# Diffusion trunk on 8 cores: order of the first loads, modulation by halves of the channels, first column group by groups of tokens

## The diff under test

The order of the first loads on the GpSimd queue is now `w_ada` 0 and 2, `f1w1` of the first column group, `w_ada` 1 and 3, `f1w3` of the first column group; x of groups 1 and 2 is loaded only once `w_ada` 3 (the fourth one loaded) is there. Blocks 0 and 2 are shift and scale of the first 512 channels, 1 and 3 of the other 512; each pair has its own PSUM bank, and its channels of group 0 are modulated when it is there. The products of the first column group go by token groups (four hidden blocks of group 0, then of 1, then of 2). Norm and modulation of groups 1 and 2 stand between these products on every engine: squares behind the silu of idx 1 and 4, the sums, the root, the scaling and the modulation behind idx 2 and 5.

```diff
@@ -228,7 +228,7 @@
         "pconst", "vconst",
-        "ad_in", "ad_si", "ada", "mod", "ad_mm", "ad_ev", "ad_tr", "ad_md",
+        "ad_in", "ad_si", "ada", "mod0", "mod", "ad_mm", "ad_ev", "ad_tr", "ad_md",
         "nsq", "nss", "nrt", "nrx", "hh",
@@ -527,6 +527,10 @@
+F1SEQ = [(fc, g) for g in range(3) for fc in range(4)] + [(fc, g) for fc in range(4, NFF) for g in range(3)]
 ADA_AT = {k: 3 + (k - 4) * 18 // 13 for k in range(4, 18)}
@@ -553,6 +557,9 @@
     Y.dma_start(out=T.gnorm[:], in_=I["g_norm"]).then_inc(S.ad_in, 16)
     c0 = 0
     for g in range(3):
+        if g == 1:
+            Y.wait_ge(S.aw0[3], 16)
         for x, o, n in xpieces(T, g, False):
             Y.dma_start(out=x[:].rearrange("p k n -> p (k n)"), in_=I["xT"][:, c0:c0 + KC * n]).then_inc(S.xld[g], 16)
             c0 += KC * n
@@ -621,14 +628,13 @@
-def pool_ffn_gate_load(k, run, w1, w3, cg):
+def pool_ffn_gate_load(k, run, src, cg, w):
     G, T, S = k.nc.gpsimd, k.T, k.S
     nc = 128 * CGS[cg]
-    for w, src in enumerate((w1, w3)):
-        slot, _ = RING[(run, cg, w)]
-        c0 = KC * 128 * CG0[cg]
-        G.dma_start(out=T.ring[slot][:, 0:KC * nc], in_=src[:, c0:c0 + KC * nc]).then_inc(S.wr[slot], 16)
+    slot, _ = RING[(run, cg, w)]
+    c0 = KC * 128 * CG0[cg]
+    G.dma_start(out=T.ring[slot][:, 0:KC * nc], in_=src[:, c0:c0 + KC * nc]).then_inc(S.wr[slot], 16)
 def pool_ada_load(k, b):
@@ -645,7 +651,9 @@
         if cg >= 2:
             G.wait_ge(S.h3, 3 * (CG0[cg - 2] + CGS[cg - 2]))
-        pool_ffn_gate_load(k, "ffn1", I["f1w1"], I["f1w3"], cg)
+        if cg:
+            pool_ffn_gate_load(k, "ffn1", I["f1w1"], cg, 0)
+            pool_ffn_gate_load(k, "ffn1", I["f1w3"], cg, 1)
         while ada < 18 and ADA_AT[ada] < CG0[cg] + CGS[cg]:
             pool_ada_load(k, ada)
@@ -669,7 +677,8 @@
         else:
             G.wait_ge(S.g4, 48)
-        pool_ffn_gate_load(k, "ffn2", I["f2w1"], I["f2w3"], cg)
+        pool_ffn_gate_load(k, "ffn2", I["f2w1"], cg, 0)
+        pool_ffn_gate_load(k, "ffn2", I["f2w3"], cg, 1)
         if cg == 1:
             G.wait_ge(S.x2, 16)
@@ -752,8 +761,11 @@
     G.affine_select(T.mneg[0][:], T.mneg[0][:], [[1, 128]], ALU.is_ge, NEG, base=0, channel_multiplier=-1).then_inc(S.pconst, 1)
     G.affine_select(T.mneg[1][:], T.mneg[1][:], [[-1, 128]], ALU.is_ge, NEG, base=0, channel_multiplier=1).then_inc(S.pconst, 1)
-    for b in range(4):
-        G.dma_start(out=T.gT[:, b * 4096:(b + 1) * 4096], in_=I["w_ada"][b]).then_inc(S.aw0[b], 16)
+    for i, b in enumerate((0, 2, 1, 3)):
+        G.dma_start(out=T.gT[:, b * 4096:(b + 1) * 4096], in_=I["w_ada"][b]).then_inc(S.aw0[i], 16)
+        if i % 2:
+            pool_ffn_gate_load(k, "ffn1", (I["f1w1"], I["f1w3"])[i // 2], 0, i // 2)
     pool_ffn1_loads(k)
     for b in range(4):
@@ -811,33 +823,33 @@
         E.matmul(ps[:, 0:n], T.onesb[:], sqv[:, 1, 0:n], start=False, stop=(i == 3)).then_inc(S.nss, 1)
-def pe_gate_products(k, cg, idx0, before):
+def pe_gate_products(k, i0, i1, before):
     T, S, E = k.T, k.S, k.nc.tensor
-    ncol = 128 * CGS[cg]
-    idx = idx0
-    for j in range(CGS[cg]):
-        for g, n in GROUPS:
-            before(idx)
-            for w in range(2):
-                slot, val = RING[("ffn1", cg, w)]
-                wv = kcview(T.ring[slot], ncol)
-                if j == 0 and g == 0:
-                    E.wait_ge(S.wr[slot], val)
-                ps = T.ps[2 * (idx % 3) + w]
-                for kc in range(KC):
-                    inst = E.matmul(ps[:, 0:n], wv[:, kc, j * 128:(j + 1) * 128], T.hh[:, g, kc, 0:n],
-                                    start=(kc == 0), stop=(kc == KC - 1))
-                inst.then_inc(S.h3 if w else S.h1, 1)
-            idx += 1
-        fc = CG0[cg] + j
-        for b in range(4, 18):
-            if ADA_AT[b] == fc - 1 and fc != 11:
-                pe_ada_turn(k, b)
-        for b in range(4, 18):
-            if ADA_AT[b] == fc:
-                pe_ada_rows(k, b)
-    return idx
+    for idx in range(i0, i1):
+        fc, g = F1SEQ[idx]
+        cg = max(c for c in range(6) if CG0[c] <= fc)
+        j = fc - CG0[cg]
+        before(idx)
+        for w in range(2):
+            slot, val = RING[("ffn1", cg, w)]
+            wv = kcview(T.ring[slot], 128 * CGS[cg])
+            if j == 0 and g == 0:
+                E.wait_ge(S.wr[slot], val)
+            ps = T.ps[2 * (idx % 3) + w]
+            for kc in range(KC):
+                inst = E.matmul(ps[:], wv[:, kc, j * 128:(j + 1) * 128], T.hh[:, g, kc, :], start=(kc == 0), stop=(kc == KC - 1))
+            inst.then_inc(S.h3 if w else S.h1, 1)
+        if idx == 2 or idx == 5:
+            pe_norm(k, (idx + 1) // 3, 512)
+        if g == 2:
+            for b in range(4, 18):
+                if ADA_AT[b] == fc - 1 and fc != 11:
+                    pe_ada_turn(k, b)
+            for b in range(4, 18):
+                if ADA_AT[b] == fc:
+                    pe_ada_rows(k, b)
 def pe_ada_rows(k, b):
@@ -868,14 +880,12 @@
 def pe_ffn1(k):
     T, S, E = k.T, k.S, k.nc.tensor
     g3 = T.gT[:, 0:11 * 1536].rearrange("p (f n) -> p f n", f=11)
-    idx, out = 0, 0
+    out = 0
     def before0(i):
-        if i == 0:
-            E.wait_ge(S.hh, 1)
-        elif i < 3:
-            E.wait_ge(S.hh, i + 1)
-        else:
+        if i in (0, 4, 8):
+            E.wait_ge(S.hh, i // 4 + 1)
+        if i >= 3:
             E.wait_ge(S.mul, i - 2)
     def before1(i):
@@ -886,8 +896,7 @@
             E.wait_ge(S.mul, i - 2)
     for hf in range(2):
-        for c in range(3):
-            idx = pe_gate_products(k, 3 * hf + c, idx, (before0, before1)[hf])
+        pe_gate_products(k, 33 * hf, 33 * hf + 33, (before0, before1)[hf])
         order = [(oc, g) for oc in range(8) for g in range(3)] if hf == 0 else [(oc, g) for g in range(3) for oc in range(8)]
         for n, (oc, g) in enumerate(order):
@@ -1344,19 +1353,18 @@
     E.wait_ge(S.vconst, 3)
     pe_norm(k, 0, 512)
-    pe_norm(k, 1, 512)
     scv = T.silu_c[:].rearrange("p (w kc) -> p kc w", w=2)
     E.wait_ge(S.ad_si, 1)
-    for b in range(4):
+    for i, b in enumerate((0, 2, 1, 3)):
         wv = kcview(T.gT[:, b * 4096:(b + 1) * 4096], 512)
-        E.wait_ge(S.aw0[b], 16)
+        E.wait_ge(S.aw0[i], 16)
         for j in range(4):
-            oc = b * 4 + j
+            c = 8 * (i % 2) + 2 * j
             for kc in range(KC):
-                inst = E.matmul(T.ps[0][:, 2 * oc:2 * oc + 2], wv[:, kc, j * 128:(j + 1) * 128], scv[:, kc, :],
+                inst = E.matmul(T.ps[i // 2][:, c:c + 2], wv[:, kc, j * 128:(j + 1) * 128], scv[:, kc, :],
                                 start=(kc == 0), stop=(kc == KC - 1))
-    inst.then_inc(S.ada, 1)
-    pe_norm(k, 2, 512)
+        if i % 2:
+            inst.then_inc(S.ada, 1)
     pe_ffn1(k)
     pe_mixer(k)
@@ -1411,12 +1419,20 @@
 def act_ffn1(k):
-    for fc in range(22):
-        for g in range(3):
-            act_silu(k, 3 * fc + g, 512)
-        for b in range(4, 18):
-            if ADA_AT[b] == fc:
-                act_ada(k, b)
+    T, S, A = k.T, k.S, k.nc.scalar
+    for idx, (fc, g) in enumerate(F1SEQ):
+        act_silu(k, idx, 512)
+        if idx in (1, 4):
+            n = (idx + 2) // 3
+            A.wait_ge(S.xld[n], (16, 32, 16)[n])
+            act_norm_squares(k, n, n, False)
+        if idx in (2, 5):
+            act_norm_root(k, (idx + 1) // 3, 512)
+        if g == 2:
+            for b in range(4, 18):
+                if ADA_AT[b] == fc:
+                    act_ada(k, b)
 def act_ffn2(k):
@@ -1649,10 +1665,9 @@
     A.wait_ge(S.ad_in, 48)
     A.activation(out=T.silu_c[:], in_=T.craw[:], func=AF.Silu).then_inc(S.ad_si, 1)
     A.wait_ge(S.vconst, 3)
-    for g in range(3):
-        A.wait_ge(S.xld[g], (16, 32, 16)[g])
-        act_norm_squares(k, g, g, False)
-        act_norm_root(k, g, 512)
+    A.wait_ge(S.xld[0], 16)
+    act_norm_squares(k, 0, 0, False)
+    act_norm_root(k, 0, 512)
     act_ffn1(k)
     for g in range(3):
         A.wait_ge(S.res, 24 + 8 * (g + 1))
@@ -1734,21 +1749,27 @@
     g3 = T.gT[:, 0:11 * 1536].rearrange("p (f n) -> p f n", f=11)
     out = 0
     for hf in range(2):
-        for f in range(11):
-            fc = 11 * hf + f
-            for g in range(3):
-                if hf == 1 and f == 0 and g == 0:
-                    V.wait_ge(S.o, 24)
-                dve_gated(k, 3 * fc + g, g3[:, f, g * 512:(g + 1) * 512], 512)
-            for b in range(4, 18):
-                if ADA_AT[b] == fc - 1 and f:
-                    dve_mods(k, b)
+        for idx in range(33 * hf, 33 * hf + 33):
+            fc, g = F1SEQ[idx]
+            f = fc - 11 * hf
+            if idx == 33:
+                V.wait_ge(S.o, 24)
+            dve_gated(k, idx, g3[:, f, g * 512:(g + 1) * 512], 512)
+            if idx in (2, 5):
+                n = (idx + 1) // 3
+                dve_norm_scale(k, n, n, False)
+                dve_norm_mod(k, n, n, 512, 0)
+            if g == 2:
```

(34 more changed lines are left out.)

## The program it belongs to

```python
def rmsnorm(x, g):
    xf = x.astype(jnp.float32)
    y = xf * lax.rsqrt(jnp.mean(xf * xf, axis=-1, keepdims=True) + EPS)
    return (y * g.astype(jnp.float32)).astype(x.dtype)

def adaln(cvec, w, b):
    m = jax.nn.silu(cvec) @ w + b
    return m.reshape(cvec.shape[0], N_MOD, D_MODEL)

def swiglu(h, w1, w3, w2):
    return (jax.nn.silu(h @ w1) * (h @ w3)) @ w2

# layer(), D_MODEL = 1024, D_FF = 2816
    hh = rmsnorm(x, g[0]) * (1 + m[1]) + m[0]
    x = x + 0.5 * m[2] * swiglu(hh, p['ffn1_w1'][l], p['ffn1_w3'][l], p['ffn1_w2'][l])
```

## The kernel as it stood

| | before |
|---|---|
| time, median of 3 runs | 1269.46 us |
| lowest and highest | 1268.4, 1423.45 us |
| the profiled execution's own time | 1268.41 us |
| its span on the slowest core (core 5) | 1267.3 us |
| spans of the 8 cores | 1246.7 to 1267.3 us |
| TensorE busy | 1114.7 us (88%) |
| VectorE, ScalarE busy | 462.9 us (37%), 386.5 us (30%) |
| chain that ended last | PE 69%, DMA 12%, ACT 7%, DVE 5%, issue 5% |

### Profiler output for the unedited kernel

One profiled execution on the slowest core, in us unless ns is written; L12 is line 12 of the kernel. 1 busy time (PEld: TensorE's weight loads), 2 busy tenths in 40 slices (PEclk: granted clock), 3 DMA queues, 4 the chain that ended last, 5 costly groups with the idle time before them and its releaser, 6 DMA issues.

```text
span 1267.3 us, 19973 instructions; the slowest of 8 cores (1246.7 to 1267.3 us)
## 1 busy us (share of the span) xinstructions
PE 1114.7 (88%) x7006; PEld 607.0 (48%) x7006; DVE 462.9 (37%) x1008; ACT 386.5 (30%) x822; POOL 76.5 (6%) x141
## 2 busy tenths in 40 slices
PE   1399999999999969899999858888877999989998
PEld 0144444444444425554665534555544458646565
DVE  1331213311112545532543545656643335312211
ACT  2311110011111233334334246776654113311100
POOL 2001000000100010000000011111011000100000
PEclk8599999999999989987999879999976999989999
DMA  9972992054983024222043072200044904994211
GB/s 199 207 127 37 159 173 38 1 80 87 155 152 67 1 41 82 38 67 59 26 101 75 27 126 60 46 31 25 11 74 93 176 1 72 171 184 77 48 39 63
DMA packets 30451, 104.46 MB, mean 82 GB/s; under 512 B 7892, under 2 KB 17236, under 8 KB 21780
## 3 DMA queue, kind: packets, MB, share of 16 engines
q0 software_dynamic: 15920, 81.60, 38.2%
q1 hardware_dynamic: 14436, 21.59, 5.5%
HBM read 173.22 MB, written 11.55 MB: 146 GB/s over the span
## 4 chain that ended last, share of the span: by engine, by line
PE 69%; DMA 12%; ACT 7%; DVE 5%; issue 5%; POOL 1%; ACTq 0%; SPq 0%; DVEq 0%; POOLq 0%
PE ps L829 13%; PE ps L907 9%; PE ps L1016 8%; PE ps L946 7%; PE ps L1323 7%; DMA wring<-f1w 6%; PE ps L966 5%; PE ps L1005 4%; DMA arena<-w_ada 4%; PE ps L1000 3%; PE ps L1259 3%; DMA wring<-f2w 2%; ACT arena L1609 2%; PE pst L1056 2%; PE ps L1337 2%
## 5 line engine op out<-in xcount | busy, mean ns | idle before, releaser
L829 PE MATMUL ps<-hh,wring 128*128 128x512 bf16 x1056 | 232.9, 381 | 12.9 <-DVE hh L1686 9.6
L1719 DVE TENSOR_TENSOR arena<-arena,ps 128x512 bf16<-128x512 f32 (+1 forms) x110 | 69.6, 634 | 299.7 <-PE ps L829 210.1
L829 PEld LDWEIGHTS ps<-hh,wring 128*128 128x128 bf16 x1056 | 102.0, 98 | 141.4 <-issue 22.3
L1410 ACT ACTIVATE arena<-ps 128x512 f32<-128x512 f32 (+1 forms) x110 | 60.9, 555 | 320.8 <-PE ps L829 226.6
L1016 PE MATMUL ps<-hh,wring 128*128 128x512 bf16 (+1 forms) x704 | 140.4, 349 | 4.0 <-ACT arena L1440 2.4
L946 PE MATMUL ps<-hh,wring 128*128 128x512 bf16 (+1 forms) x704 | 117.5, 330 | 6.0 <-DMA wring<-f2w 5.1
L907 PE MATMUL ps<-arena 128*128 128x512 bf16 x528 | 114.8, 379 | 0.0
L1016 PEld LDWEIGHTS ps<-hh,wring 128*128 128x128 bf16 x704 | 66.2, 99 | 63.2 <-issue 17.6
L946 PEld LDWEIGHTS ps<-hh,wring 128*128 128x128 bf16 x704 | 69.1, 98 | 53.8 <-issue 10.0
L907 PEld LDWEIGHTS ps<-arena 128*128 128x128 bf16 x528 | 51.4, 98 | 62.1 <-issue 0.4
L1005 PE MATMUL ps<-wring,hh 128*128 128x256 bf16 x576 | 68.6, 273 | 0.1
(11 more groups left out here) (240 smaller groups left out, 1299.1 us busy)
## 6 DMA issues: line engine op xcount, KB each, us to landing
arena<-w_ada POOLq DMA_DIRECT2D x18, 1024.0 KB, 17.6
wring<-w_ml POOLq DMA_DIRECT2D x14, 1024.0 KB, 9.4
wring<-f1w POOLq DMA_DIRECT2D x8, 1024.0 KB, 39.6
wring<-f2w POOLq DMA_DIRECT2D x8, 1024.0 KB, 13.8
arena<-w_mg POOLq DMA_DIRECT2D x6, 1024.0 KB, 24.9
arena<-f1w POOLq DMA_DIRECT2D x8, 704.0 KB, 20.6
arena<-f2w POOLq DMA_DIRECT2D x4, 1408.0 KB, 27.1
nC<-stage SPq DMA_DIRECT2D x16, 256.0 KB, 2.2
```

Of the source, the lines that this page charges most:

```text
L829: inst = E.matmul(ps[:, 0:n], wv[:, kc, j * 128:(j + 1) * 128], T.hh[:, g, kc, 0:n], start=(kc == 0), stop=(kc == KC - 1))
L1410: A.activation(out=T.sil[idx % 2][:, 0:n], in_=T.ps[2 * (idx % 3)][:, 0:n], func=AF.Silu).then_inc(S.sil, 1)
L1719: V.tensor_tensor(dst, T.sil[idx % 2][:, 0:n], T.ps[2 * (idx % 3) + 1][:, 0:n], ALU.mult).then_inc(S.mul, 1)
```

## Timing with the edit

Run time went up by 0.83%.

| | before | after |
|---|---|---|
| times of the runs compared | 1268.4, 1268.46, 1269.46 us | 1276.44, 1278.36, 1279.36, 1280.81 us |
| ratio to before, 95% interval | | 1.0083 [1.0062, 1.0104] |
| profiled execution, and the span of its slowest core | 1268.41, 1267.3 us (core 5) | 1278.36, 1277.0 us (core 0) |
| TensorE busy on that core | 1114.7 us | 1112.7 us |

The change makes the kernel slower by 0.8%, about 10 us.

A forecast was written before the change was run, and what follows sets the result against it. Loading was taken to bound the kernel's start. A 19 us earlier start, less about 14 + 3 us of waits and 1 to 2 us at low clock, left near zero gain: 1267 us predicted, range 1260 to 1275.

The forecast's parts named there:

- near 59 us: Forecast landing of x of group 1, loaded behind the fourth w_ada block, from earlier 2048 KB loads of about 19 and 13 us.
- the low clock: TensorE restarting at low clock after waits in the first column group, forecast to add 1.5 to 3 us.
- The start: Fourth w_ada block forecast at 41 to 45 us, TensorE's first product at 46 to 48 us, 18 to 20 us earlier.
- Waits in TensorE's queue: TensorE idling in the first column group: about 14 us for group 1, about 3 us more for group 2.
- The sum: 19 us gained, about 14 + 3 us returned as waits, 1 to 2 us at low clock: near zero gain.
- Everything later: Work behind the first column group, forecast to hang on counts that TensorE reaches at the same moments.
- The other side: Strongest opposing case: group 1's x takes 20 us or more, column group ends 6 us later, 1275 us; no separate chance.

## Review

### Why the prediction was wrong

The main cause of the slowdown is that the norm work of token groups 1 and 2 was moved out of the time in which TensorE waited for loads and into the queue of its products, where 3.5 and 7 us of products have to cover a chain of some 10 us for each group. With x of groups 1 and 2 loaded at once, as before the change, and the norm work left between the products, the kernel took 1278.78 us; with nothing changed against that but the norm work put ahead of the products it took 1263.42 us, against 1268.80 us before. Loading x late is no gain and no loss by itself while the norm work stands there: 1278.86 us with it, 1278.78 us without (x is then there in time, but the first product comes at 61.1 instead of 49.3 us, and the column group ends at 122.0 us in the mean of the cores, against 121.6). The norm work put ahead of the products with x still loaded late was not tried.

The prediction had this mechanism and forecast the waits; what it had wrong is the size of its terms. The one that decided is the landing of x of group 1: the chain that ends the column group runs through it, and it landed at 69.56 us where "near 59 us" was forecast. Of the 13.8 us by which the end was missed (122.12 for 108.3 us), 10.6 are this landing; behind it, 52.6 us passed where the forecast had 49.3, and 2.2 of these 3.3 us are the low clock (3.7 us in the products behind the landing, where 1.5 were forecast).

Step by step, with the profiled execution of the change:

- **The start.** I said that the fourth w_ada block would arrive at 41 to 45 us and the first product come at 46 to 48 us, a gain of 19 us. Measured: 45.8 and 49.27 us, a gain of 16.6 us. The rate was right: 12.3 MB at some 300 KB/us are 41 us, and the chain shows 41.09 us; but the transfers begin at 4.7 us, so that the early end of my range left their start out.
- **x of group 1 "lands near 59 us".** This step failed: it landed at 69.56 us. It was issued 3 us later than I had put it (at 46.2 us), and took 23.3 us where I had put 16. I had taken the mean of the two transfers of 2048 KB before (19 and 13 us). They aren't alike: group 1 comes in two transfers of 1024 KB, each row of 8 KB, and takes its turn with the other queue packet by packet (290 packets against 291 while it moved before); group 2 comes in rows of 16 KB. With group 2 put first behind the w_ada blocks, it landed in 17.2 us and group 1 took 19.4 us. In the change and with group 2 put first alike, hardly anything of x moves in the first 4 us after such a late issue (in the change 5 packets of x beside 85 of weights between 46 and 50 us, on the other cores 1 to 22 of x); in the kernel before, the transfer of group 1 followed group 0 on its queue and had no such start. The 4 us and the 19.4 us make up the 23.3.
- **Waits in TensorE's queue, "about 14 + 3 us".** Measured 12.1 + 6.6 us around group 1 and 1.6 + 3.5 us around group 2, together 23.8. The mechanism and the chain behind it (squares, sums, root, scaling, modulation) were as told, and from x to the modulated group 1 it took 15.7 us (69.56 to 85.25) where I had 15.5. Around group 1 the waits are 4.7 us more than forecast: group 1 was ready 10.7 us later, while the first product and the four pairs of group 0 account for 6 us (2.3 and 3.7). Around group 2 the 5.1 us are near my own path, which has 4.7 us between the end of group 1's four pairs (74.5 + 4 x 3.45 us) and 93 us; the sum counted only 3 of them.
- **The low clock, "1.5 to 3 us".** Measured 7.3 us against 1.1 us before, 6.2 more. Of the 7.3, 3.0 us are in the first 48 products, 0.6 in the next 16, 2.0 us in the 32 behind the second wait, 0.1 in the next 32 and 1.6 us in the last 64. The granted clock was 0.78 in the first and in the third of these. The first 3.6 us lie ahead of the wait for group 1, so that only 3.7 us could move the end.
- **The sum.** By TensorE's time, 19 - 17 - 1.5 gave a gain of about half a microsecond; 16.6 - 23.8 - 6.2 gives a loss of 13.4, and 13.3 were measured at the end of the column group (122.12 against 108.84 us). These terms hang together: a better start would only have made the wait for group 1 longer.
- **Everything later.** That the rest would move as it is held: 12.6 us at the end of the column group and 12.4 us at the end of the span, in the mean over the cores. The slowest core, which is the metric, moved by 10 us.
- **The other side.** I named "x for group 1 takes 20 us or more, and both groups come late", with the column group ending 6 us later and 1275 us. That is what happened, with 23.3 us, 13.3 us and about 1279 us, and it should have had the weight of the likeliest case: a transfer that took 19 us before, right behind another on its queue, couldn't be put at 16 us.

### What to carry to other kernels

Work that lies in an idle time ahead of the first product cost nothing here; the same work put between products costs its latency chain less what the products in between can cover, so write that chain down (here 10 us against 3.5 and 7 us) before starting the products early. Beginning 16 us earlier gained nothing here, since the products then waited 23.8 us and ran 6.2 us slower. Follow the chain to its end, too: the last product hung on the landing of x of group 1, not on the first product. When a load is held back to let another pass, read its time from the trace for its own shape and its own place: rows of 8 KB got about 0.6 of the bandwidth of rows of 16 KB beside the same competitor (2.01 MB in 19.4 us, 2.15 MB in 12.9 us).

### What the runs showed of the hardware that was not expected

- Two busy queues shared the engines by packets, not by bytes or time: 291 and 290 packets in 19.2 us before, 153 and 153 with x of group 2 alone in its queue. A queue with rows of 16 KB moved 2.15 MB in 12.9 us, one with rows of 8 KB needed 19 us for about the same.
- A transfer issued while the other queue had a backlog moved 5 packets (0.04 MB) in the 4 us behind its issue (1 to 22 packets on the eight cores). Whether it is the backlog or the first transfer after a pause that costs this was not tried.
- Beside the 23.8 us of the gaps themselves, the products behind the four gaps of the change ran 4.3 us slower than at full clock; the first 48, at the start, lost 3.0 us more, where the one start of before cost 1.1 us.
